# Three more raw slots for the weight loads, and a last down chunk that ends in 64 rows

## The edit

Three slots are added (`EXTRA` 6 to 9). Number 6 is the first 2048 columns of `work` (free when all score tiles are transposed), number 7 the place of own's stationary parts (between two uses of it), number 8 the fourth place of the parts ring. 6 and 7 are used once (`USED_ONCE`) and not handed on. As the fourth place of parts is given up, the ring of v weights has 3 places and the late one 6; v weights are split one step later, and the lead in the MLP is 3 halves instead of 4 until it is given up. The units at which the extra slots begin are moved.

The end: VectorE adds the lower rows of banks 2 and 3 as they stand after chunk 14 to the lower rows of `x_dup`, and TensorE folds `x_dup` into the upper 64 rows of these banks (`fold`), before h = 2 and h = 3. The halves h = 4, 5, 6 are then multiplied into 64 rows only, as three products of parts (`down_upper_rows`, six matmuls a half, the product of the two low parts left out). The last half is not split: two float32 matmuls take `relu_sq` and the raw half (`down_plain`). Banks 2 and 3 need no final addition and no final fold. The last unit is loaded as 512, 256 and 256 KB. ScalarE issues its own two stores.

```diff
 B_BACK_COL = (0, 256, 0, 128)
-RAW_RING, EXTRA = 9, 6
-SPLIT_RING, LATE_RING = 4, 7
+RAW_RING, EXTRA = 9, 9
+SPLIT_RING, WV_RING, LATE_RING = 4, 3, 6
 LEAD_GIVEN_UP = 3
...
 Q_BEFORE = [B_HALVES + n for n in (0, 2, 3, 5, 6, 8, 10, 12, 14, 16, 18, 20, 22, 24, 24, 24)]
-WV_SPLIT_AT = (22, 24, 26, 28)
+WV_SPLIT_AT = (22, 24, 26)
...
             use("xk", min((n + 3) // 2, NK - 1))
-        if 2 <= n < WEIGHS - 2:
-            use("wv", n + 2)
+        if 2 <= n < WEIGHS - 1:
+            use("wv", n + 1)
     later = [("wo", k) for k in range(9)] + [("own", 0)] + [("wo", k) for k in range(9, NK)] + [("up", i) for i in range(4)]
...
         raw = sb("raw", [P, RAW_RING, 2048])
-        w_parts = sb("w_parts", [P, SPLIT_RING, 2, 1024], F32R)
+        with nc.sbuf_tensor("w_parts_and_own", [P, SPLIT_RING + 1, 2, 1024], F32R) as w_parts:
+            own = w_parts[:, SPLIT_RING, :, :].rearrange("p t c -> p (t c)")\
+                .rearrange("p (k t q) -> p k t q", k=NK, t=2)
+        raw_places = sb("raw_in_place_of_parts_or_own", [P, SPLIT_RING + 1, 2048])
         x_parts = sb("x_parts", [P, 2, 2, 1024], F32R)
-        own = sb("own_stationary", [P, NK, 2, NQ], F32R)
...
         relu_t, relu_sq = work[:, 2048:2304], work[:, 2304:2560]
-        final_rows, final_sq = work[0:NQ, 0:2048], work[0:NQ, 2048:2560]
+        final_rows, final_sq = work[0:NQ, 0:2048], work[0:NQ, 2560:3072]
         extra = [work[:, 3072 + 2048 * e:5120 + 2048 * e] for e in range(4)]
-        extra += [same_place[:, 0:2048], same_place[:, 2304:4352]]
+        extra += [same_place[:, 0:2048], same_place[:, 2304:4352],
+                  work[:, 0:2048], raw_places[:, SPLIT_RING, :], raw_places[:, SPLIT_RING - 1, :]]
+        USED_ONCE = (RAW_RING + 6, RAW_RING + 7)
         ident = sb("ident", [P, P])
...
-        EXTRA_FIRST = {3: UNIT["wk", 4] + 10, 1: UNIT["wk", 4] + 22, 0: UNIT["wk", 4] + 31, 2: UNIT["wk", 4] + 45,
-                       4: UNIT["wk", 4] + 40, 5: UNIT["wk", 4] + 49}
+        AFTER = {3: 11, 1: 21, 0: 29, 2: 46, 4: 41, 5: 51, 6: 24, 7: 31, 8: 8}
+        EXTRA_FIRST = {e: UNIT["wk", 4] + later for e, later in AFTER.items()}
         START = {u: RAW_RING + e for e, u in EXTRA_FIRST.items()}
...
                 SLOT.append(SLOT[BEFORE[u]])
-            held.append(u)
+            if SLOT[u] not in USED_ONCE:
+                held.append(u)
         LOADS = [SLOT[:u + 1].count(SLOT[u]) - (SLOT[u] == SLOT[0]) for u in range(len(SLOT))]
...
         s_relu, s_rsq, s_hh, s_hid = sem("relu_made"), sem("relu_squared"), sem("hidden_hi"), sem("hidden_lo")
-        s_last = [sem("first_half_of_last_unit_loaded"), sem("second_half_of_last_unit_loaded")]
+        s_last = [sem("first_half_of_last_unit_loaded"), sem("third_quarter_of_last_unit_loaded"),
+                  sem("last_quarter_of_last_unit_loaded")]
+        s_low = sem("lower_rows_of_last_banks_added")
+        s_lastmm = sem("last_bank_complete")
         s_gfin = sem("g_final_loaded")
...
+
+        def final_bank(g):
+            return bank[4 + g if g < 2 else g][0:NQ, :]
+
+        def final_ready(g):
+
+            return (s_fint, g + 1) if g < 2 else (s_lastmm, 1) if g == 3 else MULTIPLIED["down", 4 * CHUNKS - 2, 1]
...
             w = W_NUM[half]
-            late = w - W_NUM["wo", 0, 0]
-            if late < SPLIT_RING:
+            wv, late = w - W_NUM["wv", 0, 0], w - W_NUM["wo", 0, 0]
+            if wv < 0:
                 return w_parts[:, w % SPLIT_RING, :, :], W_ORDER[w - SPLIT_RING] if w >= SPLIT_RING else None
-
-            place = (w_parts[:, 0, :, :], w_parts[:, 1, :, :], w_parts[:, 2, :, :], w_parts[:, 3, :, :],
+            if late < 0:
+                return w_parts[:, wv % WV_RING, :, :], W_ORDER[w - (WV_RING if wv >= WV_RING else SPLIT_RING)]
+
+            place = (w_parts[:, 2, :, :], w_parts[:, 0, :, :], w_parts[:, 1, :, :],
                      x_parts[:, 0, :, :], x_parts[:, 1, :, :], probs_parts)[late % LATE_RING]
+            if late < WV_RING:
+                return place, W_ORDER[w - WV_RING]
             return place, W_ORDER[w - LATE_RING] if late >= LATE_RING else ("xk", NK // 2 - 1, 1)
...
                     sp.wait_ge(s_y, NK)
+                if u == EXTRA_FIRST[6]:
+                    sp.wait_ge(s_tr, TILES)
+                if u == EXTRA_FIRST[7]:
+                    sp.wait_ge(s_backa, 3)
+                if u == EXTRA_FIRST[8]:
+                    sp.wait_ge(*MULTIPLIED["wqac", 11, 1])
                 slot_free(u)
...
-                    for part in range(2):
-                        cols = slice(1024 * part, 1024 * part + 1024)
-                        sp.dma_start(raw_of(u)[:, cols], w_down[i][:, cols]).then_inc(s_last[part], 16)
+                    for part, (first, end) in enumerate(((0, 1024), (1024, 1536), (1536, 2048))):
+                        sp.dma_start(raw_of(u)[:, first:end], w_down[i][:, first:end]).then_inc(s_last[part], 16)
                     continue
...
             sp.dma_start(g_fin, g_final.rearrange("(o c) -> o c", o=1).to_broadcast([NQ, D])).then_inc(s_gfin, 16)
-            for n, g in enumerate((0, 2, 1, 3)):
-                sp.wait_ge(s_done[n % 2], n // 2 + 1)
+            for g in range(2):
+                sp.wait_ge(s_done[0], g + 1)
                 sp.dma_start(out[:, 512 * g:512 * g + 512], final_rows[:, 512 * g:512 * g + 512]).then_inc(s_out, 16)
...
                 for h in range(8):
-                    if (n > 0 or h >= 4) and not (n == LEAD_GIVEN_UP and h < 4) and done[0] < len(ORDER):
+                    if (n > 0 or h >= 4) and not (n == LEAD_GIVEN_UP and h < 3) and done[0] < len(ORDER) - 1:
                         split(1)
...
             for g in range(4):
-                act.wait_ge(s_fint, g + 1)
+                act.wait_ge(*final_ready(g))
                 if g > 0:
                     act.wait_ge(s_fsq, g)
-                nc.scalar.activation(final_sq, bank[4 + g][0:NQ, :], ACT.Square, accum_out=fin_ss[:, g:g + 1])\
+                nc.scalar.activation(final_sq, final_bank(g), ACT.Square, accum_out=fin_ss[:, g:g + 1])\
                     .then_inc(s_fsq, 1)
...
                     .then_inc(s_done[1], 1)
+                act.wait_ge(s_done[1], g - 1)
+                act.dma_start(out[:, cols], final_rows[:, cols]).then_inc(s_out, 16)
...
                 for h in range(8):
-                    if (n > 0 or h >= 4) and not (n == LEAD_GIVEN_UP and h < 4) and done[0] < len(ORDER):
+                    if (n > 0 or h >= 4) and not (n == LEAD_GIVEN_UP and h < 3) and done[0] < len(ORDER) - 1:
                         split(1)
...
                         hidden_parts(copied)
-                    if n == len(MLP) - 1 and h in (3, 5, 7):
+                    if n == len(MLP) - 1 and h == 0:
+                        dve.wait_ge(*MULTIPLIED["down", 4 * CHUNKS - 5, 1])
+                        for g in (2, 3):
+                            cols = slice(512 * g, 512 * g + 512)
+                            nc.vector.tensor_tensor(x_dup[NQ:P, cols], bank[g][NQ:P, :], x_dup[NQ:P, cols], ALU.add)\
+                                .then_inc(s_low, 1)
+                    if n == len(MLP) - 1 and h in (3, 5):
                         add_final((h - 3) // 2)
-            add_final(3)
             dve.wait_ge(s_gfin, 16)
...
                 cols = slice(512 * g, 512 * g + 512)
-                nc.vector.tensor_tensor(final_rows[:, cols], bank[4 + g][0:NQ, :], g_fin[:, cols], ALU.mult)\
+                nc.vector.tensor_tensor(final_rows[:, cols], final_bank(g), g_fin[:, cols], ALU.mult)\
                     .then_inc(s_fing, 1)
...
+            def down_upper_rows(h):
+
+                w = ready("down", 4 * CHUNKS - 4 + h // 2, h % 2)
+                for i in range(2):
+                    k = 2 * (h % 2) + i
+                    last = three(bank[h // 2][0:NQ, :], [hid[:, (CHUNKS - 1) % 2, k, t, :] for t in range(2)],
+                                 [w[:, t, 512 * i:512 * i + 512] for t in range(2)], False)
+                last.then_inc(s_w, 1)
+
+            def down_plain():
+
+                w = raw_half(("down", 4 * CHUNKS - 1, 1))
+                pe.wait_ge(s_rsq, CHUNKS)
+                for i in range(2):
+                    pe.wait_ge(s_last[1 + i], 16)
+                    last = mm(bank[3][0:NQ, :], relu_sq[:, NQ * (2 + i):NQ * (3 + i)], w[:, 512 * i:512 * i + 512], False)
+                last.then_inc(s_lastmm, 1)
+
+            def fold(g):
+
+                pe.wait_ge(s_low, g - 1)
+                mm(bank[g][0:NQ, :], halves[:, :], x_dup[:, 512 * g:512 * g + 512], False)
+
             def final_sum(g):
...
                 for h in range(8):
-                    up(c, h) if kind == "up" else down(c, h)
+                    if n == len(MLP) - 1 and h in (2, 3):
+                        fold(h)
+                    if n == len(MLP) - 1 and h == 7:
+                        down_plain()
+                    elif n == len(MLP) - 1 and h >= 4:
```

(5 more changed lines are left out.)

## The program it belongs to

```python
h = rmsnorm(x, g_attn);  proj = h @ w_in          # 2048 x 6144: q, k, v of three head groups
out_a = dilated_attention(...)                     # 6 heads
out_b = diff_attention(...)                        # 4 heads, two softmax maps each
out_c = stick_breaking_attention(...)              # 6 heads
x = x + concatenate([out_a, out_b, out_c]) @ w_out # 2048 x 2048
h = rmsnorm(x, g_mlp)
x = x + square(relu(h @ w_mlp_in)) @ w_mlp_out     # 2048 x 8192, 8192 x 2048
return rmsnorm(x, g_final)
```

## Where the time went without the edit

| | us |
|---|---|
| median of 3 runs | 743.31 (742.88 to 744.85) |
| the profiled execution, its own time | 742.0 |
| its span on core 4, the slowest | 740.3 |
| spans of all cores | 729.7 to 740.3 |
| busy on core 4: TensorE, its weight loads, VectorE, ScalarE | 641.4, 508.4, 583.7, 519.0 |
| DMA | 227.69 MB, mean 308 GB/s |

### Its profile

The page is one execution under the profiler, slowest core; times in us unless marked ns, Lnnn a source line. Parts: engine busy times, 40 slices in busy tenths (PEclk is TensorE's granted clock), DMA queues, the critical chain, the costliest instruction groups (busy, mean ns, idle before and its releaser), DMA issues.

```text
span 740.3 us, 8984 instructions; the slowest of 8 cores (729.7 to 740.3 us)
## 1 busy us (share of the span) xinstructions
PE 641.4 (87%) x3300; PEld 508.4 (69%) x3300; DVE 583.7 (79%) x643; ACT 519.0 (70%) x671; POOL 4.9 (1%) x13
## 2 busy tenths in 40 slices
PE   4799999999989999997579999998787777777775
PEld 1588899999989889865468877765454444444442
DVE  3599945757669889899697899987788777777775
ACT  4587735646686877786578889877667766766664
POOL 0000010000000000000000000000000000000000
PEclk9899999999999999998877888888899999999998
DMA  8999999877885899999999999999999999999991
GB/s 257 340 336 338 332 277 327 260 239 236 275 281 173 239 336 316 289 330 339 345 343 342 322 346 341 343 337 335 339 340 345 338 337 339 343 339 338 337 296 41
DMA packets 32826, 227.69 MB, mean 308 GB/s; under 512 B 3744, under 2 KB 3872, under 8 KB 5712
## 3 DMA queue, kind: packets, MB, share of 16 engines
q1 hardware_dynamic: 31792, 225.10, 91.3%
q10 hardware_dynamic: 992, 2.03, 1.3%
HBM read 226.53 MB, written 0.58 MB: 307 GB/s over the span
## 4 chain that ended last, share of the span: by engine, by line
PE 39%; DMA 34%; DVE 19%; ACT 4%; issue 2%; SPq 0%; ACTq 0%; DVEq 0%
PE bank L1220 39%; DVE w_parts L893 9%; DMA work<-w_down 9%; DMA queries_and_late_slots<-w_down 9%; DMA raw<-w_up 9%; DMA raw<-w_down 5%; DVE x_parts L893 5%; DMA raw<-wqb 2%; DVE softplus_and_probs L893 2%; ACT w_parts L579 2%; ACT x_parts L579 1%; DVE work L1164 0%; PE bank L1326 0%; DVE carried_ring L1084 0%; DVE hidden L1174 0%
## 5 line engine op out<-in xcount | busy, mean ns | idle before, releaser
L893 DVE TENSOR_TENSOR w_parts<-raw,w_parts 128x1024 fp32r<-128x1024 f32 x139 | 166.3, 1221 | 27.1 <-ACT w_parts L579 26.9
L579 ACT ACTIVATE w_parts<-raw 128x1024 fp32r<-128x1024 f32 x139 | 141.5, 1050 | 38.7 <-PE bank L1220 12.6
L1220 PE MATMUL bank<-w_parts,own_stationary 128*128 128x512 f32 x496 | 146.0, 435 | 23.7 <-DVE w_parts L893 23.5
L1220 PEld LDWEIGHTS bank<-w_parts,own_stationary 128*128 128x128 f32 x496 | 94.7, 205 | 66.5 <-DVE w_parts L893 43.8
L893 DVE TENSOR_TENSOR x_parts<-raw,x_parts 128x1024 fp32r<-128x1024 f32 x86 | 104.0, 1221 | 24.9 <-ACT x_parts L579 24.6
L579 ACT ACTIVATE x_parts<-raw 128x1024 fp32r<-128x1024 f32 x86 | 89.2, 1052 | 16.7 <-DMA raw<-w_down 9.3
L1220 PE MATMUL bank<-w_parts,hidden 128*128 128x512 f32 x292 | 87.0, 438 | 12.3 <-DVE w_parts L893 12.2
L893 DVE TENSOR_TENSOR w_parts<-work,w_parts 128x1024 fp32r<-128x1024 f32 x68 | 80.2, 1220 | 12.7 <-ACT w_parts L579 12.5
L1220 PEld LDWEIGHTS bank<-w_parts,hidden 128*128 128x128 f32 x292 | 55.8, 207 | 38.1 <-DVE w_parts L893 29.5
L1220 PE MATMUL bank<-carried_ring,x_parts 128*128 128x384 f32 (+4 forms) x480 | 80.4, 314 | 0.9 <-DVE carried_ring L899 0.7
L579 ACT ACTIVATE w_parts<-work 128x1024 fp32r<-128x1024 f32 x68 | 68.5, 1052 | 15.4 <-DMA work<-w_up 7.1
(11 more groups left out here) (176 smaller groups left out, 773.2 us busy)
## 6 DMA issues: line engine op xcount, KB each, us to landing
raw<-w_up SPq DMA_DIRECT2D x37, 1024.0 KB, 33.2
raw<-w_down SPq DMA_DIRECT2D x35, 1024.0 KB, 32.0
work<-w_down SPq DMA_DIRECT2D x19, 1024.0 KB, 33.0
work<-w_up SPq DMA_DIRECT2D x18, 1024.0 KB, 31.4
raw<-wv SPq DMA_DIRECT2D x13, 1024.0 KB, 10.3
raw<-wqac SPq DMA_DIRECT2D x12, 1024.0 KB, 19.0
raw<-wk SPq DMA_DIRECT2D x10, 1024.0 KB, 17.9
queries_and_late_slots<-w_up SPq DMA_DIRECT2D x9, 1024.0 KB, 24.1
```

Source lines behind the costliest of these rows:

```text
L579: nc.scalar.activation(parts[:, 0, :], raw_half(half), ACT.Copy).then_inc(s_hi, 1)
L893: nc.vector.tensor_tensor(parts[:, 1, :], src, parts[:, 0, :].bitcast(F32), ALU.subtract)\
L1220: return nc.tensor.matmul(o, a, b, start=start, stop=True, skip_group_check=True)
```

## Measured

About level: a run takes 0.36% less time than it did.

The changed kernel took 741.17 us in the median of 17 runs (738.96 to 744.92), the kernel before 743.79 in 17 (740.82 to 746.49): ratio 0.9964, 95% interval 0.9947 to 0.9982. The forecast was 0.9968. The profiled execution took 739.9 us, its slowest core 0 spans 738.0.

What follows compares the result with a forecast made beforehand. Weight loads after the last DMA hole, plus a tail, were taken to bound the kernel. Slot -3.1, thin queue +0.3, tail +0.4 sum to -2.4 us: median 743.31 to 740.9, ratio 0.9968, range 737.2 to 743.8.

Steps and rivals of the forecast that it cites:

- Weight loads set the end, so places behind the gate count: Loads left after the last DMA hole, the gate at 303 us (x_k 7's slot freed), set the end.
- a gate that moves: Sign of being wrong: the gate at 303 us, expected to stay where it is, would move.
- One slot's worth, 3.1 us: Behind the gate at 303 us, only one of three new slots counts: 1 x 3.11 us gained.
- The thin queue at 372 us, +0.3: Residual stage, load issued at about 372 us with 4.3 us in flight: 0.3 us lost, bounds 0 and 1.2.
- The rival of a residual stage that stretches: Residual stage, ring of six: the slot at 372 us frees late; a 5.5 us slip gives 746.1; chance 0.11.
- The tail, +0.4: End of the kernel: chain +0.8 to +1.1, output -0.4; taken as +0.4 us, bounds -1.8 and +1.5.
- the groups' +0.4: TensorE's last chunk: three groups of six take 4.5 us where four groups of four took 4.1.
- 0.4 stick out: Added folds and additions fall into TensorE's 2.45 us wait for the last-but-one unit; 0.4 us shows, 1.9 without cover.
- 64-column groups cost what 128-column ones do: Last chunk's matmuls: 64 weight columns priced as 128, groups 0.4 us more; at half cost, 1.8 less.
- The clock at the end: Core 4's end: half clock cost 1.7 us; staying at 2.4 GHz gives 739.2; chance 0.2, inside the forecast's 0.52.
- rival 2: The one-unit gain is lost at the 372 us queue, the tail or both: 741.7 to 742.9 us, chance 0.32.
- The last unit in three pieces, 0 taken: End of the loads: the last unit as 512, 256 and 256 KB costs 0 us, upper bound 0.8.

Runs made afterwards that it cites:

- slots_only: The slots, shorter parts rings and w_v order of the change with the old end, against the kernel before: ratio 0.9958.
- tail_only: The new end alone, slots and rings as in the kernel before, against the kernel before: ratio 1.0023.
- after_again: The changed kernel itself measured once more, unaltered, against the kernel before on the same chip: ratio 0.9986.
- x_rows_slots_later: The changed kernel with the slots of x_k units taken 4 places later in the order of reuse; ratio 0.9943 to the kernel before.

## Afterwards

### Why the forecast came out right, and which step failed

- *Weight loads set the end, so places behind the gate count.* Shown, by three distances and the order of reuse. The prediction's sign of being wrong, a gate that moves, did come in the profile of after (by 3.9 us), but with the clock and not with the slots: in slots_only it lies 0.5 us later.
- *One slot's worth, 3.1 us.* Measured 2.6 to 2.7 at rows 15, 3.2 at down 14 (129.0 to 125.8, slots alone). Right. The two last units did not land 3 us earlier on the clock of the profile, 0.7 only for the last but one, because the gate came later; counted from the gate the loads end 4.7 us earlier.
- *The thin queue at 372 us, +0.3.* About nothing: with the slots alone the load there lands 2.9 us earlier against the gate, after 2.6 at rows 15. The 4.3 us in flight were worked out for core 4; the mean over the cores is 6.4 in slots_only and 5.3 in after. The price was too high as well, though within its bounds: core 4 of after, with 3.0 us in flight, lost nothing. In the means a cost shows one place further on (1.0 us at 2.7 in flight). The rival of a residual stage that stretches did not show.
- *The tail, +0.4.* This term failed. With the additions and folds where the change puts them the tail is 19.3 in after and 19.0 to 21.1 in the others, against 17.7: +1.3 to +3.4, above the +0.4 everywhere and above its bound of +1.5 in all but tail_only. Of it the groups' +0.4 was about right (0.3), and the stores' -0.4 was -0.1. The "0.4 stick out" of the additions and folds is what was mis-sized: the first group of six starts 1.6 to 2.9 us later behind its unit's landing than before (tail_only, after, after_again), 3.6 in x_rows_slots_later. The failure is in the cover: I took the 2.45 us of one core, whose last-but-one unit was late, for a gap that each core has, and laid both the folds and the additions into it. The other seven cores of the same trace have 0.3 to 1.3 us there. And the additions stand ahead of the second split and so make a gap of their own, 1.39 us, before the cover begins; my price without cover, 1.9, was that of the folds alone. A part of the larger tails is the lower clock among the first groups, which the prediction did not have: in the kernels with the additions and folds where the change puts them, cores with it have a mean tail of 20.5 to 21.9 us, cores without it 18.5 to 20.0. From the last landing to the end, core 3 took 13.1 us, where 12.8 were forecast.
- *64-column groups cost what 128-column ones do.* Shown; the rows, core 4 of after, 717 to 727 us (busy us, mean ns):

```profile
L1251 PE MATMUL bank<-w_parts_and_own,hidden 128*64 128x512 f32 x6 | 1.5, 392 | 0.0
L1251 PE MATMUL bank<-w_parts_and_own,hidden 128*128 128x512 f32 x4 | 1.2, 420 | 0.0
...
L1251 PEld LDWEIGHTS bank<-w_parts_and_own,hidden 128*64 128x64 f32 x6 | 0.8, 134 | 0.5
L1251 PEld LDWEIGHTS bank<-w_parts_and_own,hidden 128*128 128x128 f32 x4 | 0.7, 188 | 0.9 <-DVE w_parts_and_own L919 0.8
```

  A group of six starts the fold behind it after 1.53 us (720.54 to 722.07 in the timeline), 0.25 a matmul. The weight load alone is shorter, 134 against 188 ns, and hidden beside the products. The Trainium skill, "TensorE: Matmul & The Clock Gate", section "LDWEIGHTS (loading the stationary operand)", has the load in proportion to the stationary columns; the rows agree in direction and not in size: it falls by 29% where the columns are halved.
- *The clock at the end.* The half clock of the earlier trace rows came back on none of the eight cores of after: from the first group of six to TensorE's end are 8.5 us on each, against 9.8 on core 4 before. On core 0 of after, the slowest, there are 17.5 us from the last-but-one landing to the end, against 19.0 on core 4 before. This alone is 1.5 of the 2.3 us between the two profiled spans, so their agreement with the forecast of -2.4 is luck in good part; in the mean over the cores the span is even 0.9 us longer after (735.4 against 734.5). The runs' ratio is what supports the size.
- *Why the total came near.* The total was luck in part. The tail cost 1.2 us more than forecast in after (+1.6, not +0.4), up to 3 in other traces. Against it stand a thin queue that cost 0.3 less, and in the profiled execution loads that came faster: down 14 is 4.3 us nearer the gate where slots_only has 3.2. In after_again the change gave 0.9986, which is in rival 2's range. "The unit is won and partly lost in the tail" is what happened, in a size that lay at the forecast in one measurement and at the rival in the other; their intervals overlap, so the two are not shown to differ. The rival's other half, the queue, had no part in it.
- *The last unit in three pieces, 0 taken.* On core 0 of after the last-but-one unit lands at 720.46 and the pieces at 721.69, 722.30 and 722.89: 1.2, 0.6 and 0.6 us apart, so the two quarters came at the rate of the half. The Trainium skill, "DMA: Bandwidth & Descriptors", section "Bandwidth", tells to batch to 1 MiB or more; behind a full queue the quarters of 256 KB lost nothing here, as the last piece lands 4.7 us behind the last-but-one unit in the mean over the cores of after, and 4.8 before.

### What to carry to other kernels

Count the slots' gain at the last gate in load order: only a slot that is still in rotation there counts, one place is one transfer, and reordering which slots come free first can buy a place as well as memory does. An idle gap behind a transfer at the end of a stream is cover only if every core has it; check it on all cores before work is laid into it, and put additions behind the splits that the next product waits for. When two executions differ, count from the last common event, not from the start.

### What the runs showed of the chip that I had not expected

- A granted clock of 0.81 while TensorE is fully busy: in after for 7 to 15 us at a time, two or three times ahead of the gate, with a gate 4 us later; in before's profile none occurred there. It came with the execution or the chip, not with the kernel. The stretches are the same on two neighbouring cores and differ from pair to pair: in after 15.1 us each on cores 0 to 3 (two on cores 0 and 1, three on cores 2 and 3), about 12 us on cores 4 and 5, 7 to 9 us on cores 6 and 7; in before one of 146 to 149 us on cores 0, 1, 4 and 5 alone.
- The lower level (0.50) can fall on the last chunk itself: on one core of eight in after, on five in after_again, the same kernel, 1.5 us each.
- Four 128 KB stores land about 0.6 us apart whether one queue or two issue them.
- The cores of one kernel end up to 15 us apart (734.3 to 749.6 in tail_only), and the time is that of the last; a mean over the cores of one trace shows a microsecond that 12 runs do not.
